# Direct chunks, S5 tables and S5 loads rearranged in an eight-core hybrid decoder step

### What does this kernel compute?

```python
def _ffn_half(x, g, w_gu, w_down):          # D_MODEL 1024, D_FF 4096
    h = _rmsnorm(x, g)
    gate, up = jnp.split(h @ w_gu, 2, axis=-1)
    return (jax.nn.silu(gate) * up) @ w_down
...
for i in range(DEPTH):                      # DEPTH 2
    x = x + 0.5 * _ffn_half(x, norm_g[i, 0], ffn_w_gate_up[i, 0], ffn_w_down[i, 0])
    h = _rmsnorm(x, norm_g[i, 1])
    if i % N_MIXERS == 0:                   # diagonal state space, then gelu and a GLU
        m, r, im = _s5_mixer(h, s_re[j], s_im[j], ssm_lam_re[j], ..., ssm_w_glu[j])
    else:
        m, b = _conv_mixer(h, buf[j], conv_w_in[j], conv_w[j], conv_w_out[j])
    x = x + m.astype(x.dtype)
    x = x + 0.5 * _ffn_half(x, norm_g[i, 2], ffn_w_gate_up[i, 1], ffn_w_down[i, 1])
y = _rmsnorm(x, final_norm_g)
```

### What was edited?

Chunks 6 and 7 of half 0 in the first FFN become one double chunk, run alone between the six direct chunks of half 0 and those of half 1. The table work, 100 steps long, is spread over the 72 slots of the six direct chunks that are left (`virtual`), with its row products and transposes at other steps; the norm of half 1 is taken earlier, its squares are added by VectorE and not by GpSimd. VectorE also prepares the double chunk's operands in the sixth chunk, behind a wait for the tables' stores. S5's loads: half 0 waits for the end of the double chunk, as half 1 did; four of the eight channel tiles are loaded ahead of the blocks and the others between them; the loads back for the GLU are issued ahead of the next store, and the GLU's first products take the last channel tile last, behind a semaphore of its own.

```diff
--- before.py
+++ after.py
...
-WCHUNKS = {(0, 1): (3,), (1, 0): (3,), (1, 1): (0, 1, 2, 3), (2, 0): (0, 1, 2, 3), (2, 1): (0, 1, 2, 3),
+WCHUNKS = {(0, 0): (3,), (0, 1): (3,), (1, 0): (3,), (1, 1): (0, 1, 2, 3), (2, 0): (0, 1, 2, 3), (2, 1): (0, 1, 2, 3),
            (3, 0): (0, 1, 2, 3), (3, 1): (0, 1, 2)}
 WHALF = list(WCHUNKS)
-WRUN = [[(0, 1)], [(1, 0), (1, 1), (2, 0), (2, 1)], [(3, 0), (3, 1)]]
...
+WRUN = [[(0, 0)], [(0, 1)], [(1, 0), (1, 1), (2, 0), (2, 1)], [(3, 0), (3, 1)]]
...
-WDACC = ((2, 0), (2, 1), (3, 0), (3, 1), (4, 0), (4, 1), (5, 1), (6, 0))
+WDACC = ((0, 1), (2, 0), (2, 1), (3, 0), (3, 1), (4, 0), (4, 1), (5, 1), (6, 0))
...
-        for c in range(8):
+        for c in range(6):
             ffn(0, c, 0)
+        whalf(0, 0)
         for c in range(6):
             ffn(0, c, 1)
+        for m in range(1, KT):
+            adds(1, 0, m, self.piece[("wdn", 0, 0, 3, 0)] + 1 + m // 2)
         glu(0)
...
-        for m in range(1, KT):
-            adds(0, 1, m, self.piece[("dn", 0, 5 if m < 5 else 6, 0, 0)])
...
+            if it == 3:
+                norm(0, 1)
...
+    def virtual(s):
+
+        return range(s * 25 // 18, (s + 1) * 25 // 18)
...
+    def sp_xs(self, h, ct):
+
+        E = self.nc.sync
+        E.wait_ge(self.d_norm, 24 * self.ni[(1, h)] + 3 * ct + 3)
+        E.dma_start(out=self.w_xs[ct].rearrange("p t n -> p (t n)"), in_=self.xn[:, h, ct, :]).then_inc(self.st_xs[ct % 2], 16)
+
+    def sp_u(self, h, k):
+
+        E = self.nc.sync
+        E.wait_ge(self.st_xs[k % 2], 16 * (4 * h + k // 2 + 1))
+        for t in range(LS):
+            src = self.w_xs[k].rearrange("(g c) t n -> t c g n", c=16)[t]
+            E.dma_start(out=self.U[16 * t:16 * t + 16, 8 * k:8 * k + 8, :], in_=src).then_inc(self.ld_u[k], 16)
+
     def sp_s5(self, h):
         E = self.nc.sync
-        nrm = 24 * self.ni[(1, h)]
-        if h == 1:
-            E.wait_ge(self.d_x, self.xc[(WFINAL[0], "P4", 0)])
+        E.wait_ge(self.d_x, self.xc[(WFINAL[h], "P4", 0)])
         for b in range(2):
             for kind in ("cs", "mb", "mc", "k"):
                 self.sp_tab(h, b, kind)
-        for ct in range(KT + 1):
-            if ct == 6:
-                E.wait_ge(self.pe_bg, self.bdone("bi", h, 0))
-                self.sp_tab(h, 2, "mb")
-            if ct < KT:
-                E.wait_ge(self.d_norm, nrm + 3 * ct + 3)
-                E.dma_start(out=self.w_xs[ct].rearrange("p t n -> p (t n)"), in_=self.xn[:, h, ct, :]).then_inc(self.st_xs[ct % 2], 16)
-            if ct >= 1:
-                k = ct - 1
-                E.wait_ge(self.st_xs[k % 2], 16 * (4 * h + k // 2 + 1))
-                for t in range(LS):
-                    src = self.w_xs[k].rearrange("(g c) t n -> t c g n", c=16)[t]
-                    E.dma_start(out=self.U[16 * t:16 * t + 16, 8 * k:8 * k + 8, :], in_=src).then_inc(self.ld_u[k], 16)
+        self.sp_xs(h, 0)
+        for ct in range(4):
+            self.sp_xs(h, ct + 1)
+            self.sp_u(h, ct)
         back = 0
         for b in range(NBLK + 1):
-            if 0 < b < NBLK - 2:
+            if b + 2 < NBLK:
                 E.wait_ge(self.pe_bg, self.bdone("bi", h, b))
                 self.sp_tab(h, b + 2, "mb")
+            if b < 4:
+                if b < 3:
+                    self.sp_xs(h, b + 5)
+                self.sp_u(h, b + 4)
             if b >= 1:
                 if b + 1 < NBLK:
                     E.wait_ge(self.pe_bg, self.bdone("y", h, b - 1, 1))
@@ -916,20 +926,26 @@
                 q0, nq = pairs_of(b - 1)
                 if b >= 2:
                     E.wait_ge(self.st_ys[b % 2], self.tabv(h, b - 2))
+                while (back + 1) * 8 <= 2 * q0:
+                    self.sp_back(h, back)
+                    back += 1
                 E.wait_ge(self.a_g, 2 * (h * NBLK + b))
                 E.dma_start(out=self.w_ys[2 * q0:2 * q0 + 2 * nq].rearrange("g p n -> p g n"),
                             in_=self.U[:, 2 * q0:2 * q0 + 2 * nq, :]).then_inc(self.st_ys[(b - 1) % 2], 16)
-                if b == NBLK:
-                    E.wait_ge(self.st_ys[(b - 1) % 2], self.tabv(h, b - 1))
-                while (back + 1) * 8 <= (2 * q0 if b < NBLK else 64):
-                    for g in range(8):
-                        src = self.w_ys[8 * back + g].rearrange("(t c) n -> c t n", c=16)
-                        dst = self.xn[16 * g:16 * g + 16, h, back, :].rearrange("c (t n) -> c t n", n=NB)
-                        E.dma_start(out=dst, in_=src).then_inc(self.ld_g, 16)
-                    back += 1
             if b + 2 < NBLK:
                 E.wait_ge(self.d_s, self.sv(h, b, self.s_scan(b) + 6))
                 self.sp_tab(h, b + 2, "cs")
+        E.wait_ge(self.st_ys[(NBLK - 1) % 2], self.tabv(h, NBLK - 1))
+        for k in range(back, KT):
+            self.sp_back(h, k)
...
+    def sp_back(self, h, k):
+
+        done = self.ld_gl if k == KT - 1 else self.ld_g
+        for g in range(8):
+            src = self.w_ys[8 * k + g].rearrange("(t c) n -> c t n", c=16)
+            dst = self.xn[16 * g:16 * g + 16, h, k, :].rearrange("c (t n) -> c t n", n=NB)
+            self.nc.sync.dma_start(out=dst, in_=src).then_inc(done, 16)
...
-            self.pe_prep(s)
+            for v in self.virtual(s):
+                self.pe_prep(v)
...
+                if (f, h) == (0, 0):
+                    T.wait_ge(self.a_ln, 3 * self.ni[(0, 1)] + 3)
...
-        self.pe_norm(0, 1, s - 82)
+        self.pe_norm(0, 1, s - 72)
         it, k = divmod(s - 16, 16)
         if it < 0:
             return
-        if it < 4 and k in (10, 12):
-            self.pe_rows(it, (k - 10) // 2)
-        if 0 < it < 5 and k in (1, 2, 3, 4):
-            self.pe_transp(it - 1, k - 1)
+        if 0 < it < 5 and k in (3, 5, 7, 9):
+            self.pe_transp(it - 1, (k - 3) // 2)
+        if it < 4 and k in (13, 15):
+            self.pe_rows(it, (k - 13) // 2)
...
+    def pe_glu_first(self, h, wv):
+        T = self.nc.tensor
+        groups = [(a, n, self.g[(("ga", "gb")[a], h, 0, n)]) for n in range(3) for a in range(2)]
+        for a, n, g in groups:
+            n0, nsz = PC[n]
+            self.open(g)
+            for k in range(KT - 1):
+                T.matmul(self.bank(g)[:, 0:nsz], wv[:, a, k, :], self.xn[:, h, k, n0:n0 + nsz],
+                         start=(k == 0), stop=False)
+        T.wait_ge(self.ld_gl, 128 * (h + 1))
+        for a, n, g in groups:
+            n0, nsz = PC[n]
+            T.matmul(self.bank(g)[:, 0:nsz], wv[:, a, KT - 1, :], self.xn[:, h, KT - 1, n0:n0 + nsz],
+                     start=False, stop=True).then_inc(self.pe_grp, 1)
...
-        if (f, c, h) == (0, 7, 0):
-            for m in range(KT):
-                A.wait_ge(self.d_x, self.xv(f, c, h, m, 2))
-                self.act_square(1, h, m)
...
-        if s in (71, 83):
-            for m in (range(5) if s == 71 else range(5, KT)):
-                A.wait_ge(self.ld_xb[m], 16)
-                self.act_square(0, 1, m)
-        self.act_norm(0, 1, s - 82)
+        m, r = divmod(s - 38, 4)
+        if r == 0 and 0 <= m < KT:
+            A.wait_ge(self.ld_xb[m], 16)
+            self.act_square(0, 1, m)
+        self.act_norm(0, 1, s - 72)
...
+                if (f, c, h) == (0, 5, 0) and j == 3:
+                    if n == 0:
+                        for w in range(2):
+                            V.wait_ge(self.st_mb[w], 16 * 8)
+                            V.wait_ge(self.st_mc[w], 16 * 4)
+                            V.wait_ge(self.st_rp[w], 16 * 4)
+                    if n < 2:
+                        self.dve_T(0, 0, n)
         for i, (m, n) in enumerate(DOWN):
-            if i == (22 if (f, h) == (0, 0) and c in (5, 6) else 12) and kind in ("s5", "prep"):
+            if i == 12 and kind in ("s5", "prep"):
                 self.dve_slot(kind, arg, s)
+            if (f, c, h) == (0, 5, 0) and i in (14, 20):
+                self.dve_wsums(i // 6 - 2)
...
+        if 78 <= s < 90:
+            self.dve_norm(0, 1, range(2 * (s - 78), 2 * (s - 77)))
+        m, r = divmod(s - 40, 4)
+        if r == 0 and 1 <= m < KT:
+            self.dve_wacc(0, 1, m)
...
```

More of the change, by code:

```diff
@@ L294, in _sems @@
         self.ld_g = s("ld_g")
+        self.ld_gl = s("ld_gl")
         self.st_out = s("st_out")
@@ L409, in ffn @@
                 ends(("dn", f, c, h, i))
-            if (f, c, h) == (0, 7, 0):
-                for m in range(1, KT):
-                    adds(1, h, m, self.piece[("dn", f, c, h, 0)])
         def wproduct(t, nm, banks=range(2)):
@@ L630, in _number @@
                     bgroup(("pk", it, i), self.d_rp, 2 + 2 * it + i + 1)
-        norm(0, 1)
-        norm(1, 0)
-        s5(0)
         self.bneed = {}
-        for run, kh in enumerate(((1, 1), (4, 1), (6, 0))):
+        for run, kh in enumerate(((1, 0), (1, 1), (4, 1), (6, 0))):
             for i in range(2):
@@ L638, in _number @@
             norm(*kh)
-            if run == 0:
-                s5(1)
```

(75 more changed lines are left out.)

### What does the profiler show before the change?

How to read it: one execution, slowest core, us unless ns; L and a number is a source line. 1 busy time by engine, 2 the same in 40 slices (tenths; PEclk the granted TensorE clock), 3 DMA queues, 4 the chain that set the end, 5 groups by cost and what they waited for, 6 DMA issues and landing times.

```text
span 3120.2 us, 74002 instructions; the slowest of 8 cores (3110.8 to 3120.2 us)
## 1 busy us (share of the span) xinstructions
PE 3062.5 (98%) x23672; PEld 2269.9 (73%) x23672; DVE 2452.6 (79%) x5502; ACT 1108.8 (36%) x2405; POOL 322.2 (10%) x475
## 2 busy tenths in 40 slices
PE   8999999999999999999999999999999999999998
PEld 6666665666766667888888888888766788888875
DVE  7667767766787768888888888888777788888865
ACT  4222332324413225444344434443212244344325
POOL 0002220000300000000000000000012000000002
PEclk9999999999999999999999999999999999999999
DMA  8755777754578664444444444444444444444444
GB/s 186 158 92 89 115 149 132 142 96 69 105 146 148 110 98 72 75 83 82 82 78 81 81 82 82 82 79 81 73 69 81 74 82 80 82 82 82 82 79 146
DMA packets 197089, 303.62 MB, mean 97 GB/s; under 512 B 97520, under 2 KB 134000, under 8 KB 196720
## 3 DMA queue, kind: packets, MB, share of 16 engines
q0 software_dynamic: 62640, 227.08, 44.6%
q1 hardware_dynamic: 132448, 69.58, 8.9%
q10 hardware_dynamic: 1632, 2.23, 0.3%
HBM read 497.92 MB, written 30.06 MB: 169 GB/s over the span
## 4 chain that ended last, share of the span: by engine, by line
PE 91%; DVE 3%; issue 2%; DMA 2%; ACT 1%; SPq 1%; DVEq 0%; ACTq 0%
PE ps L1106 50%; PE ps L1078 27%; PE ps L1413 9%; PE ps L1556 2%; SPq L905 1%; DMA w_xs<-sb_xn 1%; DMA sb_x<-xT 1%; DVE sb_x L2235 0%; PE ps L1513 0%; PE ps L1500 0%; DMA sb_cs<-w_cs 0%; PE ps L1383 0%; PE ps L1477 0%; DVE sb_st L2395 0%; DVE sb_st L2392 0%
## 5 line engine op out<-in xcount | busy, mean ns | idle before, releaser
L1078 PE MATMUL ps<-sb_xnh,sb_wh 128*128 128x408 f16 (+1 forms) x4176 | 659.7, 318 | 0.0
L1078 PEld LDWEIGHTS ps<-sb_xnh,sb_wh 128*128 128x128 f16 x4176 | 404.0, 98 | 232.0 <-issue 3.0
L1106 PE MATMUL ps<-sb_T,sb_sum 128*128 128x272 f16 x4032 | 522.2, 279 | 7.1 <-ACT ps L1705 7.1
L1106 PEld LDWEIGHTS ps<-sb_T,sb_sum 128*128 128x128 f16 x4032 | 393.1, 98 | 82.8 <-issue 10.3
L953 POOL DMA_DIRECT2D sb_wh<-wpc x339 | 179.6, 530 | 2282.7 <-PE ps L1106 1496.1
L2235 DVE SCALAR_TENSOR_TENSOR sb_x<-ps,sb_x 128x272 f32<-128x272 f32 (+1 forms) x672 | 356.4, 575 | 54.8 <-PE ps L1106 48.0
L1705 ACT ACTIVATE ps<-ps 128x272 f32<-128x272 f32 x504 | 190.2, 381 | 563.6 <-PE ps L1106 451.5
L1106 PE MATMUL ps<-sb_xnh,sb_wh 128*128 128x272 f16 x2688 | 366.2, 279 | 2.4 <-ACT sb_rstd L1681 1.9
L1832 ACT ACTIVATE sb_tmp<-ps 128x408 f32<-128x408 f32 (+1 forms) x264 | 123.3, 472 | 637.5 <-PE ps L1078 629.2
L2075 DVE TENSOR_TENSOR sb_hid<-ps,sb_tmp 128x408 bf16<-128x408 f32 (+1 forms) x264 | 140.2, 533 | 238.6 <-PE ps L1078 172.8
L1413 PE MATMUL ps<-sb_hid,sb_wbf 128*128 128x408 bf16 (+1 forms) x2016 | 316.0, 318 | 4.5 <-DVE sb_x L2085 4.3
(11 more groups left out here) (256 smaller groups left out, 3855.0 us busy)
## 6 DMA issues: line engine op xcount, KB each, us to landing
sb_wh<-wpc POOLq DMA_DIRECT2D x339, 512.0 KB, 6.2
sb_wbf<-wpc POOLq DMA_DIRECT2D x90, 512.0 KB, 7.4
sb_cs<-w_cs SPq DMA_DIRECT2D x20, 408.0 KB, 5.9
sb_x<-xT SPq DMA_DIRECT2D x8, 544.0 KB, 16.3
w_xs<-sb_xn SPq DMA_DIRECT2D x16, 272.0 KB, 5.2
sb_U<-w_xs SPq DMA_DIRECT2D x128, 34.0 KB, 4.2
sb_xn<-w_ys SPq DMA_DIRECT2D x128, 34.0 KB, 4.9
yT<-sb_x SPq DMA_DIRECT2D x8, 544.0 KB, 2.8
```

Of the source, the lines that this page charges most:

```text
L1078: mm = T.matmul(self.bank(g)[:, 0:nsz], w[:, k, :], xn[:, h, k, n0:n0 + nsz], start=(k == 0), stop=(k == KT - 1))
L1106: mm = T.matmul(self.ps[:, base + b, 0:WN], lhs[:, k, :], rhs[k], start=(nm in ("P1", "P5") and k == 0), stop=(k == 3), skip_group_check=True)
```

### How long did it take before?

| What | Before |
|---|---|
| median of 3 runs | 3115.22 us (3115.18 to 3261.17) |
| profiled execution, its own time | 3121.28 us |
| its span, slowest core | 3120.2 us |
| spans of the cores | 3110.8 to 3120.2 us |
| TensorE (PE) busy | 3062.5 us, 98% |
| VectorE (DVE) busy | 2452.6 us, 79% |
| ScalarE (ACT) busy | 1108.8 us, 36% |
| GpSimd (POOL) busy | 322.2 us, 10% |
| 480 to 490 us: PE busy, granted clock | 5.69 of 10 us, 0.77 |
| 490 to 500 us: PE busy, granted clock | 10.00 of 10 us, 0.89 |
| chain of waits: table load sb_cs<-w_cs | 473.84 us, lasts 10.43 us |

### What did the forecast say?

TensorE was taken to bound the kernel where the change acts, so only its work and waits counted. The terms -5.6 - 7 + 4 = -8.6 us gave 3106 us, 3097 to 3116 in 8 of 10 cases.

### What happened to the run time?

The edit hardly moved the run time (+0.47%).

The changed kernel took 3131.99 us (median; before, beside it, 3116.76 us), a ratio of 1.0047 with a 95% interval of 1.0035 to 1.0059: slower by half a per cent, where 3106 us (3097 to 3116) was forecast.

The account below looks back on a forecast made before the run.

Parts of the forecast that it names:

- over six chunks I take half to two thirds of that, a loss of 4 us: Tables packed into 75% of the slots beside six direct chunks: VectorE at about 84%, a loss of 4 us.
- The double chunk: Chunks 6 and 7 of half 0 as one Strassen double chunk: 84.5 us against 90.1 us, a gain of 5.6 us.
- The start of S5: S5's first two direct chunks in half 0: 92.7 us as in half 1, not 99.8 us; a gain of 7 us.
- The rival that was named: Sixth chunk: packed table chain late, VectorE waits for table stores, TensorE idles, clock falls; near 3125 us; no chance given.

### Why was the prediction wrong?

It forecast 3106 us as the sum of a gain of 5.6 us (two direct chunks made one Strassen double chunk), a gain of 7 us (S5 of half 0 starting sooner) and a loss of 4 us (S5's tables packed beside six chunks). The kernel took 3132.0 us, 15 us more than before.

**The failed step: "over six chunks I take half to two thirds of that, a loss of 4 us".** The packing costs 20 us. With the tables packed beside six of eight direct chunks and no double chunk at all, the stretch up to S5 took 20.2 us longer and the kernel 3137.0 us. This is the main cause of the outcome: VectorE, which does its work in program order, came late with the hidden tiles and the adds that TensorE needs next. The forecast read VectorE's load as a mean over both phases of a chunk: 59 of 80 us busy, 84% when packed. It then took the price from the S5 stretch, where 62.3 of 80 us went with 1.5 us lost a chunk. (Half to two thirds of that over six chunks is 4.5 to 6 us, not 4, and no reason for the fraction is given.) The mean was forecast well: on core 0 VectorE was busy for 74% of the six chunks before and 82% after. But its work is spread evenly over neither phase. On core 0 before the change VectorE was busy for 12.1 to 13.0 us of each down phase of 14.7 us, mostly with the adds that empty TensorE's six PSUM banks, and from the second chunk on for 19.1 to 20.4 us of each gate and up phase of some 30 us. Packing put two table steps into the middle of the down phases of chunks 2 and 3, where one had been (in chunk 3 with an added square of 1.28 us), and more steps between the last hidden tiles, which the first down matmuls need. TensorE, with no wait there before, then waited 12.8 us in all for hidden tiles and adds on core 0. With four of the six VectorE operations of each table step left out, and nothing else changed, the six chunks fell from 296.8 to 287.4 us and the down phases of chunks 3 and 4 to 14.8 and 14.7 us.

**Chunk 5, 59.2 us in place of 45.4 us, is half of the loss, and the forecast missed both of its causes.** The change placed the norm of half 1 and eight VectorE operations of 0.7 us on S5's initial states at the same steps; four of the eight, with operations of the norm, made one lump of 5.4 us in the down phase, and TensorE stood for 3.0 us behind it. And it put the norm's statistics right behind the last table transposes, into banks that ScalarE empties by copies into two staging buffers; a store of one of them took 9.9 us to land, ScalarE waited, and TensorE waited 2.6 us for the bank. (Before the change ScalarE waited for such stores too, 10.1 us in all, but no matmul waited for it.) Four buffers alone saved 6.4 us, some 3 us of it on the cores whose clock did not fall. Four buffers, the eight operations moved to ten steps later and the side work of a down phase split over two places saved 12.2 us (3120.1 us), all work still done. With the table steps cut as well the six chunks took 278.4 us. So 18.4 of the 25.4 us that the six chunks had gained in length are VectorE's work, its place, and the store, with the clock that fell behind the waits. Of the 7.0 us left, 2.3 us are the double chunk's first product waiting for the last adds; chunk 1's down phase keeps 2.1 us, where the trace of the changed kernel shows VectorE with a row of small operations on S5's constants between the last hidden tiles (not tried by itself); some 2 us are TensorE's own table matmuls, by the difference between chunks 7 and 8 with them (90.6 us) and bare (88.4 us).

**The clock had no term in the sum, and it adds to the loss.** In the profiled execution it fell in chunk 5 on five of the eight cores. On the three where it stayed at 1.00 the chunk took 55.0 to 56.1 us, where the median is 59.2 us, and the six chunks were 21.5 to 21.8 us longer than on the same cores before, where the median is 25.4 us. So some 3 to 4 us of the median loss go with the clock (an estimate from these cores). The slowest core sets the time: core 7 took 63.9 us, 7.8 us more than core 0, and its span was 3134.0 us against 3125.6 us. From 278.3 to 281.7 us, behind the wait of 3.0 us, its granted clock was 0.50, and it took 6.70 us for 24 matmuls that core 0 did in 3.85 us. With the lumps taken apart no core's clock fell there. The page "TensorE: Matmul & The Clock Gate" of the Trainium skill (section "What's actually happening") gives TensorE two levels, 1.2 GHz when it has idled and 2.4 GHz when it has been busy. The trace agrees: 0.50 of full speed in that stretch, and 1.00 from 290 us on.

**The double chunk: right in its net number, in part by luck.** A net gain of 5.6 us was forecast. Three errors nearly cancel: the double chunk took 80.1 us, less than the 84.5 us assumed, but two bare direct chunks take 88.4 us and not 90.1 us, and its opening costs 2.3 us. Between the kernels with and without it, both packed, S5 began 5.9 us earlier and the time was 5.0 us shorter.

**The start of S5: 0.7 us in the median over the cores, and not 7 us.** The first two chunks beside S5 of half 0 did come to 92.7 us, as forecast. But the 99.8 us that they were set against were those of the slowest core alone: the other seven cores took 93.0 us already, and the six chunks beside S5 of half 0 came down from 291.4 to 290.7 us. Core 0 before had no such wait; its chain of waits, 424 to 487 us:

```profile
424.33 14.75 PE ps L1413 x96
439.07 2.76 PE ps L1078 x16
442.31 12.11 PE ps L1078 x80
...
472.30 14.75 PE ps L1413 x96
487.05 2.76 PE ps L1078 x16
```

The 7 us were also taken off the wrong time. The 3115.2 us that the forecast started from is a median of runs, and a run of 3115.2 us cannot hold a core of 3120.2 us, as the profiled execution did. In 15 executions of the kernel before, 15 of 120 core spans were above 3117 us, with a median core of 3113.4 us. Those 15 lay in eight executions, of 3118.3 to 3120.2 us; the other seven took 3114.8 to 3117.5 us. In seven executions of the kernel with the reordered loads, the lumps apart and the table steps cut, no core was above 3113.1 us, and the times lay between 3113.2 and 3114.2 us. The traces fit the reordering as the cause: with S5's loads as before, the first two chunks took 93.0 us on 15 of 16 cores and 99.8 us on one; with the reordered loads they took 92.7 us on all 48 cores of six traces. The reordering was not tried by itself. (The load in question now stands behind five channel tiles, not four as the forecast has it.)

**The rival that was named** (VectorE sitting in its new wait for the tables' stores in chunk 6 while TensorE idles and its clock falls, 3125 us) pointed the right way with the wrong mechanism: no wait of VectorE for those stores is in the trace. ScalarE's wait for a store and the fallen clock were in chunk 5.

### What carries over to other kernels?

Before work is packed beside a matmul stream, measure the helper engine's busy time in each phase of the stream, not its mean over a stretch: here a mean of 74% hid down phases of 82 to 88%, and the room was only in the gate and up phases. Look for the largest lump that will fall between two results that TensorE needs at once, and hold it against what the ring of PSUM banks can bridge. When a gain is read from a wait, check the wait on the other cores, and check that the time it is taken from holds the wait: on the slowest core of one execution it may be an accident that a change can remove from some executions and not from every core.

### What did the runs show that was not expected?

Taking 9.0 us of additions from VectorE altogether shortened the six chunks by 1 us, while moving 5.5 us of operations on the initial states (eight of 0.69 us) and splitting the side work of the down phases, with nothing taken off, shortened them by 5.8 us. In one execution the same waits left the clock at 1.00 on three cores and pulled it down on five, so that chunk 5 took anything from 55.0 to 63.9 us. And the time of the kernel before varied by 5 us between executions (3114.8 to 3120.2 us), that of the kernel with the reordered loads and the lumps apart, all work done, by 2 us (3119.5 to 3121.8 us), and with the tables' work cut by 1 us: a delay of some 6 us on one core span in eight was enough to set the time of eight of 15 executions.
